# Key projection of paged attention: four row tiles of 32 partitions over block-wise turned latents

## What was changed

Latents are no longer transposed by TensorE. VectorE turns four pages at a time in blocks of 32 x 32, straight to SBUF, so that partitions 32q to 32q+31 hold one block of 32 features for the tokens of the q-th quarter of each page. The key projection then runs on four row tiles of TensorE, each contracting 32 partitions: a half tile (128 tokens by 256 key columns, with four score columns where they belong) accumulates over eight matmuls, and the four tiles are issued in turn, two steps apart, each to its own PSUM bank out of seven. The weights are laid four times over the partitions. ScalarE squares the first half tiles to SBUF as before, and for every second half tile squares each head's 128 columns in place in PSUM with its own accumulated sum; VectorE sums only the former. The rotary scores are made in column tiles with the few query columns as weights and are turned by VectorE. The latents have three buffers, the weights of the output projection are loaded at the stage's end, and the sample loops are all written out.

```diff
+KEY_BANKS, SKEW = 7, 2
+STEPS = 8 * 2 * PAGES // 4
+ROTARY_AT, ROTARY_ENTRY = (15, 18), 8
+ENTRIES = TILES + 1
+ZERO_AT, CONTEXT_AT = 24, 44
+WIDE = 520
+TURN_AHEAD = {9: 0, 10: 1}
+TURN_START = {1: (0, 2), 3: (0, 3), 9: (1, 0), 12: (1, 1), 15: (1, 2)}
+TURN_STEPS = {2: (0, 3), 6: (1, 0), 10: (1, 1), 14: (1, 2)}
+DIVIDE_AT = (2, 5, 12, 13)
...
+    return (ENTRIES * b + (i if i < ROTARY_ENTRY else i + 1)) % KEY_BANKS
...
-        latT = scr[:, 0:1024].rearrange("p (u g c k) -> p u g c k", u=2, g=2, c=2)
-        sqd = scr[:, 1024:2048].rearrange("p (u n) -> p u n", u=2)
...
+        lat2 = pt[:, 0:16, :].rearrange("p a t -> p (a t)")[:, 0:4096].rearrange("p (j n) -> p j n", j=PAGES)
+        latb = [lat0, lat1, lat2]
+        latT = [ring[:, p // 2, 1024 * (p % 2):1024 * (p % 2) + 1024].rearrange("p (j g b) -> p j g b", j=8, g=4)
+                for p in range(4)]
+        xBC = xc[:, 4:8, :].rearrange("p a t -> p (a t)")
+        wkf = wk[:, :, :].rearrange("p a n -> p (a n)")
+        wkw = [scr[:, WIDE * w:WIDE * w + WIDE] for w in range(4)]
+        wkw += [t[:, WIDE * w:WIDE * w + WIDE] for t in (xBC, wkf) for w in range(2)]
+        rot = softp_all[:, :, :].rearrange("p a t -> p (a t)")[:, 0:512].rearrange("p (j n) -> p j n", j=PAGES)
+        sqd = [btok[:, :, :].rearrange("p a n -> p (a n)"), QR[:, :, :].rearrange("p a t -> p (a t)")[:, 0:512]]
...
+            def load_wide(l, to, c, first, n):
+                src = one("wsm", l)[:, 0:1024].rearrange("(w a) (c n) -> a c w n", a=32, c=2)[:, c, first:first + n]
+                for q in range(4):
+                    dst = to[32 * q:32 * q + 32, 0:n * WIDE].rearrange("p (w n) -> p w n", w=n)
+                    sp.dma_start(dst[:, :, 4:516], src).then_inc(wide_in.sem, 16)
...
-                        tile = min(2 * RING_IN[at - 2] + a, IN_TILES - 1)
-                        free = pj_mm(l, TILE_ORDER.index(tile) + 1)
+                        free = k_mm(l, TILES * NB - 16 * (1 - m))
...
-            def turn(l, b, u, g):
-                pe.wait_ge(*t_sb(l, 8 * b + g))
-                for q in range(2):
-                    for c in range(2):
-                        last = nc.tensor.transpose(ps[:, 0, (2 * q + c) * P:(2 * q + c + 1) * P],
-                                                   latb[u][:, 2 * g + q, c * P:(c + 1) * P], ident)
-                last.then_inc(t_mm.sem, 1)
-            def keys(l, b, u, g):
-                pe.wait_ge(*t_sb(l, 8 * b + (g + 1)))
-                for q in range(2):
-                    j = 2 * g + q
-                    pe.wait_ge(*k_sq(l, PAGES * b + (j - 1)))
-                    at = 2 * u
-                    for half in range(2):
-                        for c in range(2):
-                            last = mm(ps[:, 1 + 2 * (j % 2) + half, 0:258], latT[:, g % 2, q, c, :],
-                                      wk[:, 2 * c + half, at:at + 258], start=c == 0, stop=c == 1)
-                    last.then_inc(k_mm.sem, 1)
-                mm(ps[:, 5 + u, 8 * g:8 * g + 8], kr[:, u, g, :],
-                   qrs[:, bass.ds(b, 1), :].rearrange("p o h -> p (o h)"), start=True, stop=True).then_inc(pair_mm.sem, 1)
+            def bank_free(l, b, entry):
+                before, e = divmod(ENTRIES * b + entry - KEY_BANKS, ENTRIES)
+                if before < 0:
+                    return
+                if e == ROTARY_ENTRY:
+                    pe.wait_ge(*rot_out(l, before + 1))
+                else:
+                    pe.wait_ge(*k_sq(l, TILES * before + (e if e < ROTARY_ENTRY else e - 1) + 1))
+            def keys(l, step):
+                for q in range(4):
+                    group, w = divmod(step - SKEW * q, 8)
+                    if not 0 <= group < NB * 8:
+                        continue
+                    b, p, half = group // 8, group % 8 // 2, group % 2
+                    n, u, rows_ = 4 * group + q, b % 2, slice(32 * q, 32 * q + 32)
+                    if w == 0:
+                        bank_free(l, b, n % TILES + (n % TILES >= ROTARY_ENTRY))
+                        if not half and q == 0:
+                            pe.wait_ge(*turned(l, 4 * b + p + 1))
+                    first = 260 if half else 4 * u
+                    width = 260 if half == u else 256
+                    last = mm(ps[:, key_bank(b, n % TILES), 0:width], latT[p][rows_, w].rearrange("p g b -> p (g b)"),
+                              wkw[w][rows_, first:first + width], start=w == 0, stop=w == 7)
+                    if w == 7:
+                        last.then_inc(k_mm.sem, 1)
+            def rotary(l, b, u, half):
+                if not half:
+                    pe.wait_ge(*kr_in[u](l, 16 * 16 * (b // 2 + 1)))
+                    bank_free(l, b, ROTARY_ENTRY)
+                else:
+                    pe.wait_ge(*rot_half(l, b + 1))
+                r = slice(ROPE * half, ROPE * (half + 1))
+                for c in range(4):
+                    last = mm(ps[32 * c:32 * c + 32, rotary_bank(b), 256 * half:256 * half + 256], qrs[r, b, :],
+                              kr[r, u, c::4, :], start=True, stop=True)
+                last.then_inc((rot_mm if half else rot_half).sem, 1)
...
+            def samples(l):
+                pe.wait_ge(*wide_in(l, 16 * 12))
+                for step in range(STEPS * NB + 3 * SKEW):
+                    b, at = divmod(step, STEPS)
+                    u = b % 2
+                    if at == 0 and b < NB:
+                        pe.wait_ge(*q_in(l, b + 1))
+                        if b:
+                            pe.wait_ge(*mx_in(l, b - 1))
+                    if at in ROTARY_AT:
+                        rotary(l, b, u, ROTARY_AT.index(at))
+                    if at == ZERO_AT and not b:
                         no_context(l)
-                    if g == 4 and before is not None:
-                        context(l, before, 1 - u)
-                    keys(l, b, u, g)
+                    if at == CONTEXT_AT and b:
+                        context(l, b - 1, 1 - u)
+                    keys(l, step)
...
+                for w in range(4):
+                    for q in range(4):
+                        last = mm(ps[32 * q:32 * q + 32, 6, 128 + 64 * w:192 + 64 * w], ident[:, 32 * w:32 * w + 32],
+                                  qabs[:, :, :, :].rearrange("p b c h -> p (b c h)"), start=True, stop=True)
+                last.then_inc(qw_mm.sem, 1)
...
-            def copy_pair(l, b, g):
-                act.wait_ge(*t_mm(l, 8 * b + (g + 1)))
-                act.wait_ge(*pair_mm(l, 8 * b + (g - 1)))
-                fn(latT[:, g % 2], ps[:, 0, :], ACT.Copy).then_inc(t_sb.sem, 1)
-            def square(l, b, j, u):
-                n = PAGES * b + j
+            def square(l, b, i, u):
+                n, half = TILES * b + i, i // 4 % 2
                 act.wait_ge(*k_mm(l, n + 1))
-                first_bank, scores_at, keys_at = 1 + 2 * (j % 2), 256 * u, 2 - 2 * u
-                fn(raws[:, u, j, :].rearrange("p (a h) -> p a h", a=2),
-                   ps[:, first_bank:first_bank + 2, scores_at:scores_at + 2], ACT.Copy)
-                act.wait_ge(*k_red(l, n - 1))
-                fn(sqd[:, j % 2, :].rearrange("p (a n) -> p a n", a=2),
-                   ps[:, first_bank:first_bank + 2, keys_at:keys_at + 256], ACT.Square).then_inc(k_sq.sem, 1)
+                if half == u:
+                    fn(raws[:, u, i // 8 * 4 + i % 4, :], ps[:, key_bank(b, i), 256 * u:256 * u + 4], ACT.Copy)
+                pair, first_key = PAGES // 2 * b + i // 8 * 2 + i % 4 // 2, 0 if u or half else 4
+                if half:
+                    for h in range(2):
+                        keys = ps[:, key_bank(b, i), first_key + P * h:first_key + P * (h + 1)]
+                        last = fn(keys, keys, ACT.Square, accum_out=ssq[:, u, i // 8 * 4 + i % 4, 2 + h:3 + h])
+                    last.then_inc(k_sq.sem, 1)
+                    return
+                if i % 2 == 0 and pair >= 2:
+                    act.wait_ge(*k_red(l, pair - 1))
+                fn(sqd[n // 2 % 2][:, 256 * (n % 2):256 * (n % 2) + 256], ps[:, key_bank(b, i), first_key:first_key + 256],
+                   ACT.Square).then_inc(k_sq.sem, 1)
...
+            def query(l, b):
+                u = b % 2
+                for to, c, first, n in ((scr, 0, 0, 4), (xBC, 1, 0, 2), (wkf, 1, 2, 2)):
+                    dst = to[:, 0:n * WIDE].rearrange("p (w n) -> p w n", w=n)[:, :, 516 * u:516 * u + 4]
+                    last = fn(dst, qwide[:, first:first + n, b, c, :], ACT.Copy)
+                last.then_inc(q_in.sem, 1)
...
+            def exps(l, b, u, q):
+                if not q:
+                    act.wait_ge(*s_sub(l, b + 1))
+                    act.wait_ge(*cx_mm(l, b))
+                by_page = prob8[:, u].rearrange("p (w i) h -> p i w h", i=4)
+                to = probz[32 * q:32 * q + 32, :, 4 * b:4 * b + 8].rearrange("p (w g) h -> p g w h", g=4)
+                for g in range(4):
```

(189 more changed lines are left out.)

53 lines of the change are left out of this document (28 added, 25 removed).

## What the kernel has to compute

```python
# per layer; lat: (8 samples, 16 pages * 128 tokens, 256), w_uk: (256, 4 heads, 128)
past_lat = cache_mla_latent[l, page_table].reshape(bs, past_len, KV_RANK)
...
k_nope = rms_norm(jnp.einsum('bkr,rhd->bkhd', all_lat, lp['w_uk']), lp['kn_nope_g'])
...
s = (jnp.einsum('bqhd,bkhd->bhqk', qn, k_nope)
     + jnp.einsum('bqhr,bkr->bhqk', qr, k_rope)).astype(jnp.float32) * scale
...
p = jax.nn.softmax(s, axis=-1).astype(lat.dtype)
ctx = jnp.einsum('bhqk,bkc->bqhc', p, lat)
return jnp.einsum('bqhc,chv->bqhv', ctx, w_uv)
```

## The kernel as it stood

| what | value |
|---|---|
| median of 3 runs | 1343.51 us |
| span of the profiled execution | 1343.0 us |
| TensorE matmul busy | 1278.3 us, 95% of the span |
| VectorE busy | 601.4 us, 45% |
| ScalarE busy | 429.1 us, 32% |
| key matmuls (L659), both layers | 2048 records, 470.6 us |
| transposes of latents (L646), both layers | 512 records, 83.0 us |
| matmul share of the chain that ended last | 83%, of it L659 25% |
| score copy (L1068) | 256, 173 ns each |

### Its profile

The page is one execution under the profiler, slowest core; times in us unless marked ns, Lnnn a source line. Parts: engine busy times, 40 slices in busy tenths (PEclk is TensorE's granted clock), DMA queues, the critical chain, the costliest instruction groups (busy, mean ns, idle before and its releaser), DMA issues.

```text
span 1343.0 us, 22139 instructions
## 1 busy us (share of the span) xinstructions
PE 1278.3 (95%) x6876; PEld 1059.5 (79%) x6876; DVE 601.4 (45%) x1329; ACT 429.1 (32%) x1031; POOL 241.4 (18%) x442
## 2 busy tenths in 40 slices
PE   7999999799999999999999999988998999999897
PEld 6876877688788888877888867766787888888685
DVE  2252125445555555562223601435374555555612
ACT  2221125124344444431013212422443444444300
POOL 1110041001132233300111102400102333321010
PEclk9999899899999999998999989989998999999999
DMA  6665332236155555502467544303452444444142
GB/s 216 171 217 152 138 111 66 81 94 221 52 174 168 172 172 172 172 17 94 142 198 212 182 161 124 100 23 112 147 183 86 162 156 160 155 161 154 33 130 91
DMA packets 91032, 185.73 MB, mean 138 GB/s; under 512 B 16635, under 2 KB 52260, under 8 KB 86966
## 3 DMA queue, kind: packets, MB, share of 16 engines
q1 hardware_dynamic: 60710, 104.48, 23.4%
q0 software_dynamic: 25632, 71.85, 17.8%
q10 hardware_dynamic: 4608, 8.39, 1.7%
HBM read 170.74 MB, written 13.93 MB: 138 GB/s over the span
## 4 chain that ended last, share of the span: by engine, by line
PE 83%; issue 5%; DVE 4%; DMA 3%; SPq 1%; ACT 1%; POOLq 1%; DVEq 1%; POOL 0%; ACTq 0%; PEldq 0%
PE ps L659 25%; PE ps L559 22%; PE ps L1001 9%; PE ps L646 4%; PE ps L677 2%; PE ps L752 2%; PE ps L760 2%; PE ps L593 2%; PE ps L798 1%; DMA ring<-in_weights 1%; DMA states<-in_mlC 1%; PE ps L585 1%; PE ps L637 1%; PE ps L874 1%; SPq L311 1%
## 5 line engine op out<-in xcount | busy, mean ns | idle before, releaser
L659 PE MATMUL ps<-wk,scr 128*128 128x258 f32 x2048 | 470.6, 383 | 0.0
L659 PEld LDWEIGHTS ps<-wk,scr 128*128 128x128 f32 x2048 | 381.1, 191 | 53.7 <-issue 3.3
L559 PE MATMUL ps<-uT,ring 128*128 128x264 f32 (+1 forms) x1344 | 308.7, 393 | 1.9 <-DVE uT L1477 0.9
L559 PEld LDWEIGHTS ps<-uT,ring 128*128 128x128 f32 (+1 forms) x1344 | 249.2, 191 | 54.2 <-issue 8.1
L1331 DVE TENSOR_REDUCE ssq<-scr 128x4 f32<-128x512 f32 x256 | 170.9, 682 | 163.0 <-ACT scr L1071 162.3
L454 POOL DMA_DIRECT2D ring<-in_weights x122 | 65.3, 536 | 631.6 <-PE ps L559 378.2
L1071 ACT ACTIVATE scr<-ps 128x512 f32<-128x512 f32 x256 | 151.7, 593 | 2.3 <-DVE ssq L1331 2.3
L502 POOL DMA_DIRECT2D kr<-in_krope x256 | 135.0, 528 | 88.6 <-issue 75.7
L1068 ACT ACTIVATE raws<-ps 128x4 f32<-128x4 f32 x256 | 44.2, 173 | 292.1 <-PE ps L659 292.1
L1001 PE MATMUL ps<-pt,ring 128*128 128x264 f32 x512 | 119.0, 396 | 4.4 <-DVEq L1786 4.4
L1001 PEld LDWEIGHTS ps<-pt,ring 128*128 128x128 f32 x512 | 99.8, 196 | 22.3 <-DVEq L1786 4.7
(11 more groups left out here) (325 smaller groups left out, 1255.7 us busy)
## 6 DMA issues: line engine op xcount, KB each, us to landing
ring<-in_weights POOLq DMA_DIRECT2D x120, 512.0 KB, 4.1
lat<-in_lat SPq DMA_DIRECT2D x256, 128.0 KB, 3.2
rows<-rowscr SPq DMA_DIRECT2D x16, 1024.0 KB, 7.5
lat<-in_weights SPq DMA_DIRECT2D x8, 1024.0 KB, 4.9
kr<-in_krope POOLq DMA_DIRECT2D x256, 32.0 KB, 2.1
uT<-in_memv SPq DMA_DIRECT2D x16, 512.0 KB, 5.5
uT<-in_memk SPq DMA_DIRECT2D x16, 512.0 KB, 5.9
states<-in_ssm SPq DMA_DIRECT2D x16, 256.0 KB, 4.0
```

The lines of the kernel that those rows point to most:

```text
L559: last = mm(ps[part, bank, 0:T], w[:, k, 0:ROPE] if m == KR else w[:, k, :], u3[:, k, :], start=k == 0, stop=k == KT - 1)
L659: last = mm(ps[:, 1 + 2 * (j % 2) + half, 0:258], latT[:, g % 2, q, c, :], wk[:, 2 * c + half, at:at + 258], start=c == 0, stop=c == 1)
```

## A guess before measuring

TensorE was taken to bound the sample stage: keys 29.7, rotary 0.9, context 2.3 and shape changes 0.5 make 33.4 us a sample, 1.8 us less, 29 us in all. Forecast 1313 us, range 1270 to 1405.

## On the chip

The edit cost 2.6% of the run time.

The changed kernel takes 1379.93 us, the median of 4 runs, against 1343.8 us of the kernel before, now the median of 4 runs; the ratio is 1.0258 with a 95% interval of 1.0234 to 1.0281. It is 36 us slower. The profiled execution spans 1378.7 us (before: 1343.0).

A forecast was written before the change was run, and what follows sets the result against it.

The forecast's parts named there:

- weight loads that don't hide: Sample stage, strongest way to slower (slower: 0.32): four tiles overlap only threefold, 72.5 ns a record, 40.8 us a sample, 1433 us.
- The price of the row tiles: Key matmuls on TensorE: 58 ns a record, taken from the context's column tiles, keys 29.7 us a sample; break-even near 61 ns.
- changes of tile shape: TensorE in the sample stage: an estimated 0.5 us a sample for switching between tile shapes.
- The sum for a sample: TensorE in the sample stage: keys, rotary, context and shape changes make 33.4 us a sample, against 35.0 to 35.2 before.
- 2.3 us for the context: Context matmuls on TensorE in each sample: 2.3 us of the forecast 33.4 us.
- the rotary matmuls: New rotary on TensorE in each sample: 16 records at the 58 ns price add 0.9 us.
- stays just below TensorE: ScalarE as second limit in the sample stage: 24 us plus about 5 us a sample, just under TensorE.
- the start and the end of the stage at nothing: Sample stage's start and end, and the later load of output weights: no cost, the load hiding in the last softmax.

## Review

### Why the prediction was wrong

The forecast was 1313 us, some 30 us faster (its sum gives 1.8 us a sample, 29 us in all); measured were 1379.93 us, 36 us slower. The direction was wrong. That the time lies inside the range of 1270 to 1405 us is luck: the range reached so far for weight loads that don't hide, and those hid.

- **Main cause: TensorE reached each context, at its place in the program, before ScalarE had made its exponentials, and waited.** The changed kernel puts sixteen exponentials of 32 x 32 (226 ns each, some 3.7 us a sample) in four lots behind the squares of half tiles 11, 13, 15 and 17, and the context that needs the last of them at step 44 of the 64 steps in which a sample's keys are issued; half tile 17 itself is complete only at step 41. TensorE waited at every context, 30.4 us in all: 24.6 us at the fourteen inside the key loops, 5.8 us at the last one of each layer. With the context moved to step 56 and nothing else changed the kernel took 1342.44 us (the kernel before beside it 1345.4): the fourteen waits went and with them the whole loss of 36 us. With one exponential in place of sixteen (which leaves out the reordering of tokens that the sixteen do) it took 1333.19 us; with both edits 1330.47, and two samples took 66.45 to 66.46 us in all three, so both cure the same wait.
- **The waits cost more than their own length, in part by the clock.** From the first key matmul to the end of the last, the two layers' loops take 298.2 and 298.0 us, and 280.3 and 282.5 us with the context later: 33.4 us less, of which the fourteen waits are 24.6. Behind five of the fourteen the context ran slow, one of them with 3.00 + 0.85 us at a granted clock of 0.59; behind the other nine it took 1.93 + 0.44 us, one of them at a granted clock of 1.00, and with the context later all fourteen took 1.86 + 0.44. The five together cost 7.7 us more than at 2.30 us each. What decides whether the clock falls behind such a wait is not shown. Over the whole kernel, moving the context cut TensorE's idle time by 105.7 - 84.1 = 21.6 us and its busy time by 1273.0 - 1255.5 = 17.5 us for the same instructions, which together are the 39.1 us between the two profiled spans. Some 5 us of these lie between the two layers' stages (360.1 against 355.3 us), where the two programs do the same; they are not explained.
- **The price of the row tiles was right, even on the careful side.** The forecast took 58 ns a key record from the context's column tiles; in unbroken stretches measured were 55.3 to 55.4 ns, against 217.5 / 4 = 54.4 for perfect overlap. The rival it feared, weight loads that hold the overlap to threefold, 72.5 ns, did not happen. The 0.5 us a sample set for changes of tile shape stands on no row, and no run isolates it.
- **The sum for a sample was right where no context waited.** It said 33.4 us a sample. With the context later it is 66.45 / 2 = 33.2 us, against 35.2 before: 2.3 us for the context, as forecast, 1.1 for the rotary matmuls (0.9 forecast) and 29.8 for the rest (29.7 for keys and 0.5 for changes of tile shape). That rest holds a wait of 0.6 us for VectorE's turning of the rotary scores, which the forecast left out, so that the close agreement is in part luck. In the changed kernel a sample takes 71.87 / 2 = 35.9 us.
- **The step that failed was that ScalarE "stays just below TensorE" and so costs nothing.** That step held two engines' sums of work over a sample against each other and had no wait in it. The sum was even too high: 24 + 5 = 29 us forecast, 43.59 / 2 = 21.8 us measured, as an own sum of a half tile takes 0.61 us in the chain (1.22 us for the eight instructions of two), not 0.94. But an engine that is busy 61% of the time can still be the limit for nearly 8 us on end when one result stands behind all its other work: ahead of one context the chain of waits ran through ScalarE from 479.6 to 487.3 us, and it was busy 4.23 of the last 4.38 us. The Trainium skill, TensorEngine Tiling (Array Packing), PSUM Bottleneck, says that the evacuation of PSUM may become the bottleneck once TensorE is sped up fourfold by tiles. Here the tiles only made up for four times as many records, and the trace agrees in part at most: ScalarE, which empties the key banks, has room over a sample, and it is the order of its work that binds.
- **Summing squares on ScalarE had a part, the smaller one.** With these sums left out altogether the kernel took 1355.59 us, and TensorE's waits at the contexts fell from 30.4 to 18.8 us: 24 us came back for 71.4 us less of ScalarE's busy time. With one exponential in place of sixteen 47 us came back for 49.4 us less. With the sums back on VectorE it took 1376.61 us, no better, as ScalarE then waited for VectorE (18 us between 400 and 520 us).
- **Putting the start and the end of the stage at nothing failed too, and it hides the rest of the gain.** Even with the context later the kernel only equals the one before, although 2.0 us a sample are won. In layer 0, from the first key matmul to the end of the last, the kernel before needs 285.3 us, the changed one 298.2, and with the later context 280.3. Eight samples at their steady pace less one context would be 279.6 and 263.5 us for the first and the last of these: the start costs 5.7 us before and 16.8 us with the later context, which eats 11 of 16 us won. From the last key to the output projection it is 16.0 us before, 20.9 changed, 19.8 with the later context and 17.7 with one exponential: the sixteen exponentials stand there in a row, and TensorE, which has other work until 619.2 us, waits 2.70 us for the last of them. Layer 1 is alike: its start costs 7.6 us before and 19.0 with the later context, its end takes 14.4 and 19.9. So 16 x 2.0 = 32 us are won in the samples, and 11.1 + 11.4 + 3.8 + 5.5 = 31.8 us are lost at starts and ends. The timeline of the changed kernel and of the one before at that place, and the first exponentials and the output projection (L1062, before L1001) of the changed one in the chain:

```profile
607.04 1.25 PE L713 MATMUL ps<-wk,ring 32*128 32x260 f32 x5
...
621.87 0.65 PE L742 MATMUL ps<-lat,gates 128*32 128x256 f32 x4 [2.70 <-ACT owns L1161]
```

```profile
592.18 3.73 PE L659 MATMUL ps<-wk,scr 128*128 128x258 f32 x16
...
605.28 1.93 PE L677 MATMUL ps<-lat,gates 128*32 128x256 f32 x32
...
611.93 0.81 PE L1001 MATMUL ps<-pt,ring 128*128 128x264 f32 x1 [2.21 <-DVEq L1786]
```

```profile
617.70 0.23 ACT gates L1158
617.94 0.23 ACT gates L1158
...
621.73 0.10 ACT owns L1161
...
629.24 6.59 PE ps L1062 x16
```

- **Open:** why the start is slow. Its first softmax gets its maximum from GpSimd 14 us after asking (356.02 to 370.03 us in the changed kernel), and ScalarE stood 7.6 us on it with the later context. Moving that softmax and its context on, the exponentials by 9 to 12 of the 32 half tiles, took this wait down to 2.5 us and left the time at 1342.5 us, the waits having moved elsewhere. Two other candidates were not tried: that its keys begin at a granted clock of 0.50 to 0.60 (312 to 318 us), and VectorE's divisions in the first sample. Nor was it tried to return the sums to VectorE together with the later context.

### What to carry to other kernels

When work moves between engines, adding up each engine's time for a stage is only half of the check: for every wait of the engine that sets the pace, list what the other engine must do, in its own order, between its last release and that point, and compare it with the distance in time. Give a consumer that can be placed freely as much distance as its buffers allow; here twelve steps of the key loop, some 5 us, were worth 37 us. And one instruction that a new layout splits into sixteen is not free because it is small.

### What the runs showed of the hardware

Four float32 row tiles of 32 x 128, each with its own weight load for every record, ran side by side at 55.3 to 55.4 ns a record of 256 to 260 columns (280 records in 15.48 us, 184 in 10.19 us), 3.9 times the rate of whole-array records of 258 columns (217.5 ns). The Trainium skill, TensorE: Matmul & The Clock Gate, Measured speedup vs the span model, gives 3.07 times for four row tiles of K = 32 and N = 512; in this stream of 256 to 260 columns the trace shows more, and for such a stream the measurement decides; no run here has 512 columns. The rotary matmuls, 64 x 32 tiles, took 0.57 us for eight records, 71 ns each; why these cost more is not shown.

A square of 128 columns with an accumulated sum, in place in PSUM, is listed at 266 + 188 ns, yet two half tiles of such (four squares, four reads) take 1.22 us in the chain, 0.30 us a square: the listed durations of these neighbours on ScalarE overlap, and their sum overstates the load. The exponentials of 32 x 32 don't: listed at 226 ns, they follow each other every 0.24 us.
